# A residual sum moved to GpSimd, and normalisations moved from one group of an MLP to the next

## The chip, the cores and the metric

One core of one Trainium2 chip. The metric is the device time of the whole program in microseconds. The engines are TensorE (PE in the rows; PEld is its weight load), VectorE (DVE), ScalarE (ACT), GpSimd (POOL) and SyncE (SP), which issues most DMAs. Each runs its own program in order, and they wait for each other by semaphores.

## What is computed

One layer of a streaming encoder, for a prompt of 2048 frames and a sample of 32 frames, width 1024, all in float32. Cut to what matters here:

```python
mix = jnp.concatenate([ret_out, diff_out], axis=-1) @ w_out
x = x + rmsnorm(mix, norm_mix_post)

u = rmsnorm(x, norm_ffn_pre) @ w_up
f = jnp.square(jax.nn.relu(u)) @ w_down
x = x + rmsnorm(f, norm_ffn_post)
```

`diff_out` is an attention in which two softmaxes of each of 4 heads are combined: the second, times a ratio, is added to the first; the result weighs the values. `ret_out` is a retention and was computed in an earlier stage.

## The kernel before

Four stages follow each other: retention, the projection of the attention, `mix_phase` (attention of the prompt, output projection, norm and residual: about 905 to 1520 us) and `ffn_phase` (to the end). A tile is 128 rows. A projection is made as three matmuls of split operands (high by high, high by low, low by high), so ScalarE writes high parts and VectorE low parts throughout.

**`mix_phase`.** The loop runs over 64 items n = (t, h), 16 query tiles t by 4 heads h. For item n, VectorE combines the two exponentials in chunks of up to 512 columns (`combine`: L1324 reciprocal, L1326 ratio, L1330), scales the output of item n-1 (`o_scaled`), copies the scores of item n+2 from the banks with their maxima (`copies`, L1303 and L1306), takes the negative maximum (`negmax`) and normalises the head of item n-1 (`mix_head`, L1346). TensorE issues the scores of item n+2, transposes the combined scores of item n (`AT_in`, L1478), does one quarter of the output projection of an earlier tile (`quarter`), more scores, and the weighing of the values. The finished rows of tile t-1 are treated in the rounds of tile t: ScalarE takes the mean square of y, GpSimd the power -1/2 of it (`rstd_y`, L1157), VectorE multiplies (`y_norm`, L1363, in the round h = 2) and adds it to x (`residual`, L1370, in the round h = 3); ScalarE then squares the sum (`meansq_x`) and SyncE stores it. GpSimd's round is: `corner(n+2)`, a memset that waits for all transposes of item n; at h = 2 `rstd_y`; `rstd_o(n-1)` (L1152, needed by `mix_head`); at h = 3 `rstd_x`. In this document tile 4, head 3 is the item t = 4, h = 3. After the loop stand the rest of the last tile and the sample's tile.

**`ffn_phase`.** The 17 tiles are two blocks: 8 prompt tiles, then 8 and the sample's. In a block the hidden width 4096 is walked in 16 groups of 256. For a group TensorE makes units of hidden columns (`up`, L2065; 6 units in block 1), ScalarE `relu` and `hid_hi`, VectorE `square` (L1913) and `hid_lo` (L1919); then `down` (L2101) makes two halves of each tile, in three banks taken in turn in block 1, and VectorE adds them to `facc` (`accumulate`; L1938 copies for group 0, L1940 adds). TensorE's order is `up(s, g+1)`, then `down(s, g)`; `down` may fill a bank again only when `accumulate` has read it. VectorE's order is `hidden` of group g+1, then the `accumulate` of group g.

When block 0 ends, TensorE interleaves its last `down` with the transposes and the first units of block 1. The finished tiles of block 0 are treated in that stretch: `meansq_f` on ScalarE (square of 1024 columns, and the mean), `rstd_f` on GpSimd (L1721), `norm_f` on VectorE (L1899), then on GpSimd the sum with x (L1739), the store (L1651) and the load of x for the tile after next (L1641). GpSimd's order is fixed:

```python
for t in s.tiles[:2]:
    rstd_f(t)
for i, t in enumerate(s.tiles):
    if i + 2 < s.nb:
        rstd_f(t + 2)
```

and then for tile i the waits, the sum, the store and the load. The `accumulate` of block 1, group 0, waits for the store of the same slice of `facc`.

Of the kernel before, what the change touches and what calls it, by code (L numbers as in the profile page):

```python
# [937 lines left out]
def mix_phase(nc, banks, keep, seq, dec, x_p, x_s, q_scratch, ret_scratch, mixd_scratch, k_p, v_p, w_out, gain,  # L938
# [8 lines left out]
    with phase(nc) as ctx:  # L947
# [70 lines left out]
        def rows(j):  # L1018
            return P if j else dec
# [70 lines left out]
        with nc.Block() as block:  # L1090
# [49 lines left out]
            def _(pool):  # L1140
# [24 lines left out]

                corner(0)
# [3 lines left out]
                for n, (t, h) in enumerate(items):  # L1170
                    if n + 2 < ntot:
                        corner(n + 2)
                    if h == 2 and t:
                        rstd_y(t - 1)
                    if n:
                        rstd_o(n - 1)
                    if h == 3 and t:
                        rstd_x(t - 1)
                rstd_o(ntot - 1)
                for j in (nt - 1, nt):  # L1180
                    rstd_y(j)
                    rstd_x(j)
# [106 lines left out]
            def _(dve):  # L1289
# [76 lines left out]
                def residual(j):  # L1366
                    m = rows(j)
                    dve.wait_ge(s_x, 16 * (j + 1))
                    dve.wait_ge(s_yn, j + 1)
                    nc.vector.tensor_tensor(out=xr[0:m, :], in0=xr[0:m, :], in1=y[0:m, :], op=ALU.add).then_inc(s_x1, 1)  # L1370

# [7 lines left out]
                for n, (t, h) in enumerate(items):  # L1379
# [4 lines left out]
                    if h == 2 and t:  # L1384
                        if t == 1:
                            dve.wait_ge(s_gain, 16)
                        y_norm(t - 1)
                    if h == 3 and t:
                        residual(t - 1)
# [6 lines left out]
                    if n:  # L1396
                        mix_head(n - 1)
                o_scaled(ntot - 1)
                mix_head(ntot - 1)
                y_norm(nt - 1)  # L1400
                residual(nt - 1)
                mT_lo(nt)
                y_norm(nt)
                residual(nt)
# [119 lines left out]
def ffn_phase(nc, banks, keep, seq, dec, x1_scratch, w_up, w_down, gain_pre, gain_post, y_p, y_s):  # L1524
# [13 lines left out]
    with phase(nc) as ctx:  # L1538
# [114 lines left out]
        with nc.Block() as block:  # L1653
# [93 lines left out]
            def _(act):  # L1747
# [41 lines left out]
                def hidden(s, g, e, ended=None):  # L1789
                    for i in range(s.ku + 1):  # L1790
                        if i < s.ku:
                            relu(s, g, i, s.units)
                        if i:
                            hid_hi(s, g, e, i - 1, s.units)
                            if ended is not None and i in (1, 2):
                                meansq_f(ended, 5 + i)

                for s in shapes:
# [19 lines left out]
                    else:  # L1818
# [4 lines left out]
                        last = shapes[0]  # L1823
                        meansq_f(last, 0)
# [3 lines left out]
                        meansq_f(last, 1)  # L1828
# [3 lines left out]
                        meansq_f(last, 2)  # L1832
# [3 lines left out]
                        meansq_f(last, 3)  # L1836
# [4 lines left out]
                        meansq_f(last, 4)  # L1841
                        relu(s, 0, 4, fu)
                        hid_hi(s, 0, 0, 4, fu)
                        meansq_f(last, 5)
                        relu(s, 0, 5, fu)
                        hid_hi(s, 0, 0, 5, fu)
# [22 lines left out]
            def _(dve):  # L1869
# [53 lines left out]
                def hidden(s, g, e, ended=None):  # L1923
                    for i in range(s.ku + 1):
                        if i < s.ku:
                            square(s, g, i, s.units)
                        if i:
                            hid_lo(s, g, e, i - 1, s.units)
                            if ended is not None and i in (2, 3):
                                norm_f(ended, 4 + i)  # L1930
# [17 lines left out]
                for s in shapes:  # L1948
# [28 lines left out]
                    else:  # L1977
# [14 lines left out]
                        dve.wait_ge(s_gain_f, 16)  # L1992
                        norm_f(last, 0)
# [3 lines left out]
                        norm_f(last, 1)  # L1997
# [6 lines left out]
                        norm_f(last, 2)  # L2004
# [3 lines left out]
                        norm_f(last, 3)  # L2008
# [4 lines left out]
                        square(s, 0, 4, fu)  # L2013
                        hid_lo(s, 0, 0, 4, fu)
                        norm_f(last, 4)
                        square(s, 0, 5, fu)
                        hid_lo(s, 0, 0, 5, fu)
# [3 lines left out]
                        norm_f(last, 5)  # L2021
                    down_lo(w0 + 4)

# [208 lines left out]
```

## Time and profile before

| | |
|---|---|
| median of 3 runs | 3086.13 us (3081.66 to 3088.68) |
| profiled execution | 3086.13 us, span 3084.4 us, mean granted TensorE clock 0.972 |
| TensorE busy | 2897.8 us, 94% |
| VectorE busy | 1493.9 us, 48% |
| ScalarE busy | 925.3 us, 30% |
| GpSimd busy | 286.0 us, 9% |

The profile is of one execution. Times in rows are microseconds from the start of the span unless marked ns. A row of a timeline has the start, the duration, the engine, the line, the operation with the tiles it writes and reads, how many were merged (x), and in brackets how long the engine stood idle before and for whom. The ends of matmuls are modelled, so TensorE can be marked busy across a short wait.

### The profile page before, as it was taken

To read this page: it belongs to the slowest core of one execution; us is meant where nothing else is said; L and a number is where in the kernel's file an instruction comes from. 1 tells how busy PE (TensorE), PEld (TensorE's weight loads), DVE (VectorE), ACT (ScalarE), POOL (GpSimd) and SP (SyncE) were. 2 spreads that over 40 slices of the span, in tenths; PEclk is the share of its full clock that TensorE was granted. 3 is DMA by queue.
4 is the path that set the end of the run, shared out by engine and by line. 5 is a ranking of instruction groups with operands and counts; after the bars stand their busy time and mean duration, and the time that the engine had idled before them with its cause. 6 is when DMAs were issued, how large, how long until landed. Compare 5 with 4: busy or idle time off the path is not lost.

```text
span 3084.4 us, 39331 instructions
## 1 busy us (share of the span) xinstructions
PE 2897.8 (94%) x14977; PEld 2386.1 (77%) x14977; DVE 1493.9 (48%) x3000; ACT 925.3 (30%) x1838; POOL 286.0 (9%) x420
## 2 busy tenths in 40 slices
PE   5999996899978999999699999999989999999997
PEld 4888885677856777766578888888879899898895
DVE  3223332333236877777444454444465444544446
ACT  3222222222125666666322111211132111121112
POOL 0122211111112111110000000000021000000003
PEclk8999998899989999999799999999999999999998
DMA  4111102332432211110321111111133111111112
GB/s 148 35 34 34 34 21 85 129 120 96 145 104 99 80 59 55 56 37 27 115 83 43 54 45 50 41 54 41 41 118 103 55 41 41 41 46 49 41 55 99
DMA packets 105660, 204.63 MB, mean 66 GB/s; under 512 B 11024, under 2 KB 47888, under 8 KB 105552
## 3 DMA queue, kind: packets, MB, share of 16 engines
q1 hardware_dynamic: 103248, 194.79, 19.1%
q0 software_dynamic: 2304, 8.39, 0.8%
q8 instruction: 69, 1.13, 0.1%
q14 instruction: 39, 0.32, 0.0%
HBM read 168.28 MB, written 34.87 MB: 66 GB/s over the span
## 4 chain that ended last, share of the span: by engine, by line
PE 48%; DVE 2%; DMA 0%; ACT 0%; issue 0%; SPq 0%
PE bank L2101 24%; PE bank L2065 23%; DVE ffn_facc L1899 1%; PE bank L2056 0%; DVE ffn_upl L1873 0%; DVE ffn_facc L1940 0%; DVE ffn_hTl L1892 0%; DVE ffn_x L1886 0%; DMA ffn_raw<-in_w_up_dram 0%; DMA ffn_gain_x<-in_norm_ffn_pre_dram 0%; DVE ffn_dnl L1880 0%; DMA ffn_x<-x_scratch 0%; ACT ffn_hTh L1762 0%; ACT ffn_relu L1782 0%; DVE ffn_facc L1906 0%
## 5 line engine op out<-in xcount | busy, mean ns | idle before, releaser
L1940 DVE TENSOR_TENSOR ffn_facc<-bank,ffn_facc 128x512 f32<-128x512 f32 x510 | 346.1, 689 | 243.7 <-PE bank L2101 242.5
L2065 PE MATMUL bank<-ffn_hTh,ffn_uph 128*128 128x352 f32 (+1 forms) x1280 | 451.0, 352 | 8.7 <-DVE ffn_upl L1873 5.5
L2065 PE MATMUL bank<-ffn_hTl,ffn_uph 128*128 128x352 f32 (+1 forms) x1280 | 449.6, 351 | 0.0
L2065 PE MATMUL bank<-ffn_hTh,ffn_upl 128*128 128x352 f32 (+1 forms) x1280 | 449.3, 351 | 0.0
L2101 PE MATMUL bank<-ffn_dnh,ffn_hidh 128*128 128x512 f32 x1088 | 430.3, 396 | 9.4 <-DVE ffn_dnl L1880 6.2
L2101 PE MATMUL bank<-ffn_dnh,ffn_hidl 128*128 128x512 f32 x1088 | 430.9, 396 | 0.0
L2101 PE MATMUL bank<-ffn_dnl,ffn_hidh 128*128 128x512 f32 x1088 | 429.9, 395 | 0.0
L1913 DVE SCALAR_TENSOR_TENSOR ffn_relu<-bank,ffn_relu 128x352 f32<-128x352 f32 (+1 forms) x160 | 94.6, 591 | 484.4 <-ACT ffn_relu L1782 484.2
L2065 PEld LDWEIGHTS bank<-ffn_hTh,ffn_uph 128*128 128x128 f32 x1280 | 241.1, 188 | 33.7 <-issue 7.7
L2065 PEld LDWEIGHTS bank<-ffn_hTl,ffn_uph 128*128 128x128 f32 x1280 | 241.3, 188 | 23.7
L2065 PEld LDWEIGHTS bank<-ffn_hTh,ffn_upl 128*128 128x128 f32 x1280 | 241.0, 188 | 22.6
L2101 PEld LDWEIGHTS bank<-ffn_dnh,ffn_hidh 128*128 128x128 f32 x1088 | 205.8, 189 | 59.3 <-DVE ffn_dnl L1880 6.9
L1757 ACT ACTIVATE ffn_dnh<-ffn_raw 128x1024 fp32r<-128x1024 f32 x64 | 64.5, 1053 | 616.7 <-PE bank L2101 605.5
L1782 ACT ACTIVATE ffn_relu<-bank 128x352 f32<-128x352 f32 (+1 forms) x160 | 82.8, 517 | 535.7 <-PE bank L2065 535.7
L2101 PEld LDWEIGHTS bank<-ffn_dnl,ffn_hidh 128*128 128x128 f32 x1088 | 205.2, 189 | 47.8
L2101 PEld LDWEIGHTS bank<-ffn_dnh,ffn_hidl 128*128 128x128 f32 x1088 | 205.3, 189 | 47.5
L185 PE MATMUL bank<-retw_whi,retp_hTh 128*128 128x512 f32 x544 | 216.8, 399 | 25.7 <-DVE ret_rope_b L395 16.6
L185 PE MATMUL bank<-retw_whi,retp_hTl 128*128 128x512 f32 x544 | 213.8, 393 | 0.0
L185 PE MATMUL bank<-retw_wlo,retp_hTh 128*128 128x512 f32 x544 | 213.7, 393 | 0.0
L1303 DVE TENSOR_SCALAR_CACHE_REDUCE mix_S<-bank 128x512 f32<-128x512 f32 (+4 forms) x320 | 175.0, 582 | 64.6 <-PE bank L1437 31.5
L185 PE MATMUL bank<-dpw_whi,dpp_hTh 128*128 128x512 f32 x408 | 164.4, 403 | 8.9 <-DVE dpw_wlo L175 8.9
L1203 ACT ACTIVATE mix_S<-mix_S,mix_nm 128x128 f32<-128x128 f32 (+15 forms) x128 | 153.7, 1201 | 45.2 <-DVE mix_nm L1317 44.9
(196 smaller groups left out, 4392.3 us busy)
## 6 DMA issues: line engine op xcount, KB each, us to landing
ffn_raw<-in_w_up_dram SPq DMA_DIRECT2D x64, 512.0 KB, 4.4
ffn_raw<-in_w_down_dram SPq DMA_DIRECT2D x64, 512.0 KB, 4.1
ffn_x<-x_scratch SPq DMA_DIRECT2D x24, 512.0 KB, 4.3
retp_x<-in_x_prompt_dram SPq DMA_DIRECT2D x16, 512.0 KB, 3.6
retw_raw<-in_w_in_dram SPq DMA_DIRECT2D x8, 1024.0 KB, 5.1
dpp_x<-in_x_prompt_dram SPq DMA_DIRECT2D x16, 512.0 KB, 4.9
dp_kst<-in_cache_diff_k_dram SPq DMA_DIRECT2D x32, 256.0 KB, 2.9
mix_xr<-in_x_prompt_dram SPq DMA_DIRECT2D x16, 512.0 KB, 3.3
```

What stands on the lines that cost most here:

```text
L185: last = self.nc.tensor.matmul(out, l[:, k, :], r[:, c, k, :], start=(k == 0 and q == 0), stop=(k == kt - 1 and q == 2))
L1203: nc.scalar.activation(S[n % 2][m][:, 0:width(t)], S[n % 2][m][:, 0:width(t)], ACT.Exp, bias=nm[n % 2][:, m:m + 1], accum_out=l[n % 2][:, ...
L1303: last = nc.vector.tensor_scalar(dst[:, c:c + whole], src[:, 0:whole], 1.0, None, ALU.mult, ALU.max, accum_out=mx[b][:, m, i + 1:i + 2])
L1757: nc.scalar.activation(dnh[:, i, :], raw[i][:], ACT.Copy).then_inc(s_whi, 1)
L1782: nc.scalar.activation(rh[i % 2][:, 0:w], bank[:, 0:w], ACT.Relu).then_inc(s_r, 1)
L1899: nc.vector.scalar_tensor_tensor(out=facc[:, i, :], in0=facc[:, i, :], scalar=rf[:, t:t + 1], in1=gain_b[:], op0=ALU.mult, op1=ALU.mult).t ...
L1913: nc.vector.scalar_tensor_tensor(out=rh[i % 2][:, 0:w], in0=bank[:, 0:w], scalar=0.0, in1=rh[i % 2][:, 0:w], op0=ALU.max, op1=ALU.mult).th ...
L1940: nc.vector.tensor_tensor(out=part, in0=Dn[i % s.rd][:], in1=part, op=ALU.add).then_inc(s_add, 1)
L2065: last = nc.tensor.matmul(bank[:, 0:w], l[:, k, f * P:(f + 1) * P], r[:, k, c:c + w], start=(k == 0 and q == 0), stop=(k == 7 and q == 2))
L2101: last = nc.tensor.matmul(Dn[i % s.rd][:], l[:, c:c + P], r[:, f, n * N:(n + 1) * N], start=(f == 0 and q == 0), stop=(f == FG - 1 and q = ...
```

## The change

In `mix_phase` the function `residual` moves from VectorE to GpSimd: in the loop at h = 2 after `rstd_o`, at the end between `rstd_y` and `rstd_x`. `y_norm` stays on VectorE and moves from behind the first copies to the end of the round h = 2, behind `mix_head`. In `ffn_phase` the `meansq_f` and `norm_f` of block 0 leave the first units of block 1 and are all done in `hidden` of its group 1, two tiles a unit; GpSimd's part keeps its program.

```diff
--- before.py
+++ after.py
@@ -1163,6 +1163,12 @@
                     nc.gpsimd.tensor_tensor(out=keep.rstd_x[0:m, t:t + 1], in0=mean_x[0:m, :], in1=half[0:m, :],
                                             op=ALU.pow).then_inc(s_rx, 1)
 
+                def residual(j):
+                    m = rows(j)
+                    pool.wait_ge(s_x, 16 * (j + 1))
+                    pool.wait_ge(s_yn, j + 1)
+                    nc.gpsimd.tensor_tensor(out=xr[0:m, :], in0=xr[0:m, :], in1=y[0:m, :], op=ALU.add).then_inc(s_x1, 1)
+
                 corner(0)
                 corner(1)
                 nc.gpsimd.memset(half[:], -0.5).then_inc(s_half, 1)
@@ -1174,11 +1180,14 @@
                         rstd_y(t - 1)
                     if n:
                         rstd_o(n - 1)
+                    if h == 2 and t:
+                        residual(t - 1)
                     if h == 3 and t:
                         rstd_x(t - 1)
                 rstd_o(ntot - 1)
                 for j in (nt - 1, nt):
                     rstd_y(j)
+                    residual(j)
                     rstd_x(j)
 
             @block.scalar
@@ -1363,12 +1372,6 @@
                     nc.vector.scalar_tensor_tensor(out=y[0:m, :], in0=y[0:m, :], scalar=ry[0:m, :], in1=gain_b[0:m, :],
                                                    op0=ALU.mult, op1=ALU.mult).then_inc(s_yn, 1)
 
-                def residual(j):
-                    m = rows(j)
-                    dve.wait_ge(s_x, 16 * (j + 1))
-                    dve.wait_ge(s_yn, j + 1)
-                    nc.vector.tensor_tensor(out=xr[0:m, :], in0=xr[0:m, :], in1=y[0:m, :], op=ALU.add).then_inc(s_x1, 1)
-
                 for b in range(2):
                     nc.vector.memset(mx[b][0:CHUNK, :, 0:1], NEG)
                 for buf in (mTh, mTl):
@@ -1381,12 +1384,6 @@
                     if n:
                         o_scaled(n - 1)
                     copies(n + 2, slice(0, 2))
-                    if h == 2 and t:
-                        if t == 1:
-                            dve.wait_ge(s_gain, 16)
-                        y_norm(t - 1)
-                    if h == 3 and t:
-                        residual(t - 1)
                     if h == 1:
                         mT_lo(t)
                     copies(n + 2, slice(2, None))
@@ -1395,13 +1392,15 @@
                         wt.dve_lo(dve, slice(h, h + 1))
                     if n:
                         mix_head(n - 1)
+                    if h == 2 and t:
+                        if t == 1:
+                            dve.wait_ge(s_gain, 16)
+                        y_norm(t - 1)
                 o_scaled(ntot - 1)
                 mix_head(ntot - 1)
                 y_norm(nt - 1)
-                residual(nt - 1)
                 mT_lo(nt)
                 y_norm(nt)
-                residual(nt)
 
             @block.tensor
             def _(pe):
@@ -1792,8 +1791,9 @@
                             relu(s, g, i, s.units)
                         if i:
                             hid_hi(s, g, e, i - 1, s.units)
-                            if ended is not None and i in (1, 2):
-                                meansq_f(ended, 5 + i)
+                            if ended is not None:
+                                for n in range(2 * i - 2, min(2 * i, ended.nb)):
+                                    meansq_f(ended, n)
 
                 for s in shapes:
                     w0 = 2 * G * s.b
@@ -1820,30 +1820,22 @@
                         up_hi(w0 + 1)
                         for t in (8, 9, 10, 11):
                             x_hi(t)
-                        last = shapes[0]
-                        meansq_f(last, 0)
                         relu(s, 0, 0, fu)
                         x_hi(12)
                         hid_hi(s, 0, 0, 0, fu)
-                        meansq_f(last, 1)
                         relu(s, 0, 1, fu)
                         x_hi(13)
                         hid_hi(s, 0, 0, 1, fu)
-                        meansq_f(last, 2)
                         relu(s, 0, 2, fu)
                         x_hi(14)
                         hid_hi(s, 0, 0, 2, fu)
-                        meansq_f(last, 3)
                         relu(s, 0, 3, fu)
                         x_hi(15)
                         hid_hi(s, 0, 0, 3, fu)
                         x_hi(16)
-                        meansq_f(last, 4)
-                        relu(s, 0, 4, fu)
-                        hid_hi(s, 0, 0, 4, fu)
-                        meansq_f(last, 5)
-                        relu(s, 0, 5, fu)
-                        hid_hi(s, 0, 0, 5, fu)
+                        for i in (4, 5):
+                            relu(s, 0, i, fu)
+                            hid_hi(s, 0, 0, i, fu)
                     act.wait_ge(s_u, s.u0 + s.ku)
                     up_hi(w0 + 2)
                     if s.b:
@@ -1926,8 +1918,9 @@
                             square(s, g, i, s.units)
                         if i:
                             hid_lo(s, g, e, i - 1, s.units)
-                            if ended is not None and i in (2, 3):
-                                norm_f(ended, 4 + i)
+                            if ended is not None:
+                                for n in range(max(2 * i - 4, 0), min(2 * i - 2, ended.nb)):
+                                    norm_f(ended, n)
 
                 def accumulate(s, g, tile):
                     for n in range(2):
@@ -1989,37 +1982,31 @@
                         square(s, 0, 0, fu)
                         x_lo(12)
                         hid_lo(s, 0, 0, 0, fu)
-                        dve.wait_ge(s_gain_f, 16)
-                        norm_f(last, 0)
                         square(s, 0, 1, fu)
                         x_lo(13)
                         hid_lo(s, 0, 0, 1, fu)
-                        norm_f(last, 1)
                         accumulate(last, G - 1, 3)
                         norm_x(14)
                         square(s, 0, 2, fu)
                         norm_x(15)
                         x_lo(14)
                         hid_lo(s, 0, 0, 2, fu)
-                        norm_f(last, 2)
                         square(s, 0, 3, fu)
                         x_lo(15)
                         hid_lo(s, 0, 0, 3, fu)
-                        norm_f(last, 3)
                         norm_x(16)
                         accumulate(last, G - 1, 4)
                         x_lo(16)
                         accumulate(last, G - 1, 5)
-                        square(s, 0, 4, fu)
-                        hid_lo(s, 0, 0, 4, fu)
-                        norm_f(last, 4)
-                        square(s, 0, 5, fu)
-                        hid_lo(s, 0, 0, 5, fu)
+                        for i in (4, 5):
+                            square(s, 0, i, fu)
+                            hid_lo(s, 0, 0, i, fu)
                         up_lo(w0 + 2)
                         accumulate(last, G - 1, 6)
                         accumulate(last, G - 1, 7)
-                        norm_f(last, 5)
                     down_lo(w0 + 4)
+                    if s.b:
+                        dve.wait_ge(s_gain_f, 16)
 
                     def step(g, e, last, near):
                         if not last:
```

## Rows read from the trace of the kernel before

**Rows 1.** The page: the span, and each engine's busy time.
```profile
span 3084.4 us, 39331 instructions
...
PE 2897.8 (94%) x14977; PEld 2386.1 (77%) x14977; DVE 1493.9 (48%) x3000; ACT 925.3 (30%) x1838; POOL 286.0 (9%) x420
```

**Rows 2.** Stretches: busy us of PE, PEld, DVE, ACT, POOL; then PEclk, DMA.
```profile
1050.00:1100.00 50.00, 49.42 (x294) 37.23 (x293) 41.41 (x139) 33.31 (x82) 7.91 (x23) 1.00 0.17 59
...
2317.00:2340.00 23.00, 23.00 (x140) 22.34 (x139) 14.17 (x17) 11.60 (x22) 14.09 (x12) 1.00 0.53 184
```

**Rows 3.** Timelines of VectorE and TensorE around tile 4, head 3.
```profile
1033.49 0.34 DVE L1346 SCALAR_TENSOR_TENSOR mix_mix<-mix_osc,mix_rstd_o,kept_subw 128x128 f32<-128x128 f32 x1
...
1034.20 1.01 DVE L1330 SCALAR_TENSOR_TENSOR mix_S<-mix_S,mix_r 128x512 f32<-128x512 f32 x2
...
1035.10 0.74 PE L1478 MATMUL bank<-kept_ident,mix_S 128*128 128x128 f32 x5
```

**Rows 4.** Groups of instructions: count, busy us, mean ns, idle before.
```profile
L1739 POOL TENSOR_TENSOR ffn_facc<-ffn_facc,ffn_x 128x1024 f32<-128x1024 f32 x14 | 33.5, 2390 | 1.2 <-DMA ffn_x<-x_scratch 1.2
...
L1370 DVE TENSOR_TENSOR mix_xr<-mix_xr,mix_y 128x1024 f32<-128x1024 f32 x16 | 19.6, 1222 | 0.4
```

**Rows 5.** Timelines of VectorE and TensorE, tile 12, heads 2 and 3.
```profile
1322.86 1.28 DVE L1363 SCALAR_TENSOR_TENSOR mix_y<-mix_y,mix_ry,mix_gain 128x1024 f32<-128x1024 f32 x1 [4.17 <-POOL mix_ry L1157]
...
1325.42 2.30 PE L1437 MATMUL bank<-mix_KT,mix_qT 64*128 64x512 f32 x8 [0.55 <-DVE mix_S L1303]
1328.26 1.29 PE L1478 MATMUL bank<-kept_ident,mix_S 128*128 128x128 f32 x8 [0.54 <-DVE mix_S L1330]
```

**Rows 6.** Timelines of VectorE and GpSimd in the retention stage.
```profile
323.87 0.68 DVE L395 TENSOR_TENSOR ret_rope_b<-bank,ret_rope 128x512 f32<-128x512 f32 x1
...
324.63 1.29 POOL L326 TENSOR_TENSOR ret_qn<-ret_rope_a,ret_rope_b 128x512 f32<-128x512 f32 x1 [2.60 <-DVE ret_rope_b L395]
```

**Rows 7.** Timelines of GpSimd and VectorE in the turn of the MLP.
```profile
2281.55 2.38 POOL L1739 TENSOR_TENSOR ffn_facc<-ffn_facc,ffn_x 128x1024 f32<-128x1024 f32 x1
...
2282.28 2.73 DVE L1886 SCALAR_TENSOR_TENSOR ffn_x<-ffn_x,kept_rstd_x,ffn_gain_x 128x1024 f32<-128x1024 f32 x1
...
2329.52 0.52 DVE L1913 SCALAR_TENSOR_TENSOR ffn_relu<-bank,ffn_relu 128x352 f32<-128x352 f32 x1 [1.30 <-ACT ffn_relu L1782]
2329.96 1.44 DVE L1919 TENSOR_TENSOR ffn_hidl<-ffn_relu,ffn_hidh 128x352 fp32r<-128x352 f32 x1
```

**Rows 8.** Timelines of VectorE and TensorE, tile 15, head 3.
```profile
1474.43 0.35 DVE L1346 SCALAR_TENSOR_TENSOR mix_mix<-mix_osc,mix_rstd_o,kept_subw 128x128 f32<-128x128 f32 x1 [4.19 <-POOL mix_rstd_o L1152]
...
1476.04 1.29 PE L1478 MATMUL bank<-kept_ident,mix_S 128*128 128x128 f32 x8 [0.75 <-DVE mix_S L1330]
```

**Rows 9.** Two stretches after gaps, and the gap ahead of the second.
```profile
954.00:959.00 5.00, 4.84 (x17) 3.94 (x18) 4.12 (x16) 2.53 (x10) 1.27 (x4) 0.66 0.00 2
...
2296.00:2300.00 4.00, 4.00 (x11) 3.14 (x12) 1.54 (x4) 1.65 (x5) 2.05 (x2) 0.57 0.34 117
...
2295.31 0.68 PE L2056 MATMUL bank<-kept_ident,ffn_x 32*128 32x32 f32 x8 [1.68 <-DVE ffn_x L1886]
```

**Rows 10.** GpSimd's last rounds in the turn (timeline); ScalarE's squares (groups).
```profile
2324.25 2.38 POOL L1739 TENSOR_TENSOR ffn_facc<-ffn_facc,ffn_x 128x1024 f32<-128x1024 f32 x1
...
2328.61 2.39 POOL L1739 TENSOR_TENSOR ffn_facc<-ffn_facc,ffn_x 128x1024 f32<-128x1024 f32 x1
...
L1769 ACT ACTIVATE ffn_junk<-ffn_facc 128x1024 bf16<-128x1024 f32 x17 | 17.9, 1056 | 24.0 <-DVE ffn_facc L1940 24.0
```

**Rows 11.** Timeline of VectorE in the tail of the MLP.
```profile
3058.41 2.74 DVE L1899 SCALAR_TENSOR_TENSOR ffn_facc<-ffn_facc,ffn_rstd_f,ffn_gain_f 128x1024 f32<-128x1024 f32 x1
```

**Rows 12.** Timelines of TensorE and VectorE at `down` of block 1, group 0.
```profile
2336.45 0.39 PE L2101 MATMUL bank<-ffn_dnh,ffn_hidh 128*128 128x512 f32 x1
...
2343.99 0.50 PE L2101 MATMUL bank<-ffn_dnh,ffn_hidh 128*128 128x512 f32 x1 [0.42 <-DVE ffn_facc L1938]
...
2339.79 0.68 DVE L1938 COPY ffn_facc<-bank 128x512 f32<-128x512 f32 x1
```

## The prediction

> **What bounds the kernel now.** I read the page first: TensorE is busy for 2897.8 of 3084.4 us, VectorE 48%, GpSimd 9%, and the slices hold no long stretch in which TensorE is free [rows 1]. So an edit on VectorE, ScalarE or GpSimd changes the time only where TensorE waits for it, and the question is how near to that they are in two places: the mix stage (about 905 to 1520 us) and the turn from the first to the second block of the MLP (about 2250 to 2360 us). The stretches [rows 2] show both: TensorE is busy 49.42 of 50 us in the middle of the mix stage, but VectorE is busy too (41.41); in the turn TensorE is busy for all of 2317 to 2340. Then I read the timeline of each engine around the edited instructions.
>
> **How near VectorE is to TensorE in the mix stage.** For each item TensorE transposes the combined scores (L1478) after VectorE's combine (L1330). From the start of the combine to the transposes it takes 0.90 us where TensorE is waiting: 1034.20 to 1035.10 in tile 4 [rows 3]. The same 0.90 stands at head 3 (the item after `y_norm`) in tiles 2 to 5, 8 to 10 and 12 to 15; in tiles 1, 6, 7, 11 there are 0.4 to 1.4 us more. Little idle is marked there, yet there is no room: a later combine at head 3 moves TensorE by as much.
>
> **Removed in the mix stage.** VectorE loses `residual`, 1.22 us a tile [rows 4]. It sits between the head-3 and head-0 combines. `y_norm` (1.28 us) leaves the middle of the head-2 round. In tiles 12 to 14 VectorE idles 4.2 us ahead of it, since GpSimd reaches `rstd_y` only behind `corner`, which waits for the last transposes: TensorE then shows gaps of 0.55 and 0.54 us and scores stretched by 0.3 [rows 5]. That is 1.4 us a tile on TensorE, 4.2 in the three. The other marked gaps behind head 2 and head 3 add about 1.6 us. If this were all, the mix stage would gain about 6 us.
>
> **Added in the mix stage.** The sum goes to GpSimd, where the same 128x1024 addition of two SBUF tensors takes 2.39 us [rows 4]. GpSimd starts about 0.07 us after the VectorE operation it waits for [rows 6], and `y_norm` now is the last thing VectorE does before the head-3 combine, so the sum runs exactly when that combine wants to start. What happens then, the turn shows [rows 7, 10]: an L1886 that starts inside a GpSimd sum takes 2.73 instead of 1.28 us and ends 1.08 us after the sum; an L1919 that starts inside the sum of 2328.61 takes 1.44 instead of 0.52 and ends 0.40 after it; the L1913 beside it, which reads a bank and one SBUF tensor, keeps its 0.52. All eleven VectorE operations with two SBUF inputs that start inside such a sum behave so, and none that reads a bank does. The combine has two SBUF inputs, so has the small ratio (L1326) before it.
> The Trainium skill ("SBUF — State Buffer", section "Who interferes with whom") says that such an instruction and a GpSimd instruction that reads SBUF exclude each other for the whole of whichever began first. The trace agrees (2.73 against 1.28 us). By that rule the move is a loss of about 21 us in this stage, and without it a gain of about 6.
>
> The price, from the end of `y_norm`: 0.07 to the start, 2.39 of sum, then 0.55 (a 512-wide combine that was already waiting: 0.75 less the 0.20 that waiting operations save) to 1.0 (if the ratio waits too), and 0.15 to TensorE: 3.2 to 3.6 us. Without the sum it is 1.27 (1033.83 to 1035.10). So the transposes come 1.9 to 2.3 us later; I take 2.1. Tile by tile, less the room: tiles 1 to 7 lose 0.9, 1.9, 1.9, 2.1, 1.9, 1.5, 1.1 (tile 1 and 3 by the gap that the missing 1.22 us closes at head 0): 11.3. The missing 1.22 us brings nothing more, as from head 3 to head 0 TensorE has its own 6.0 us of work. In tiles 8 to 11 the wait ahead of `y_norm` (1.6 to 1.9) is saved first, but `mix_head` then waits for `rstd_o`, which follows `rstd_y`: lost 1.4, 1.6, 1.6, 1.2, together 5.8. In tiles 12 to 14 I place `mix_head`'s end at 1324.1, `y_norm`'s at 1325.4 and the transposes at 1328.6 against 1328.26: 0.35 each, 1.0. In tile 15 no scores are left; `y_norm`, which ran in a wait, now starts after `mix_head` and directly ahead of the last combine: 1.2 for it and 2.0 for the sum, 3.2 [rows 8]. At the end `mT_lo` comes 1.2 us earlier, the last residual ends 1.2 later: zero. Sum of the mix stage: **+21**. What lies below: -6 if the sum hides; above: 15 x 2.3 = 35.
> Longer gaps also let TensorE's clock fall: after a gap of 1.99 us the granted clock over 954 to 959 is 0.66 (part of it at 1.2 instead of 2.4 GHz), after the gap at 2295 it is 0.57 [rows 9], matmul pitch 0.43 against 0.23 us for some 8 matmuls, 1.6 us. Gaps of 1.38 and 1.69 us had no fall, so a few of the new ones of 2 us will: bounds 0 and 12 x 1.6 = 19, I take **+4** (nearest to the mixed picture of those rows).
>
> **The turn: removed.** Six `meansq_f` (1.36 us of ScalarE each) and six `norm_f` (1.28 us) leave the first units of block 1; two of each are in group 1 already. TensorE's only gaps beside them are 0.45 at 2285 (the L1886 of [rows 7], held by a sum) and 1.68 at 2295.31 [rows 9], of which 1.2 is the `norm_f` ahead of `norm_x(16)`; the fall of the clock behind it (1.6) may go too. Together -3.2, at least -1.2.
>
> **The turn: added.** All eight of each are now done inside `hidden` of group 1, two a unit. ScalarE has room: two of 1.36 (1.06 for the square and 0.30 for reading the sum and the mean) and 0.96 for `relu` and `hid_hi` are 3.7 us, and TensorE delivers a unit every 3.81 (24 matmuls) [rows 10]. GpSimd has not. Its program is `rstd_f(t+2)`, sum(t), store, next load, so `norm_f(3)` needs sum 0 finished, and `norm_f(7)` sums 0 to 4. One round costs 4.36 us where nothing else holds it (2324.25 to 2328.61) [rows 10]; before, the rounds lay apart because the means came apart. `rstd_f(2)` can come at 2327.9 to 2328.3 (third `meansq_f` at 2327.3); two `norm_f` hold the first sum to 2329.4, `rstd_f(3)` ends at 2333.8, and the rest follow by 4.4: `rstd_f(7)` at 2351.4. Sum 5 begins at once and holds `norm_f(7)` as in the tail, where each takes about 2.8 [rows 11]: it ends at 2354.9, `hid_lo(5)` at 2355.4. Only then does VectorE's queue reach the first `accumulate` of group 0 (L1938), which today begins at 2339.79. TensorE begins that `down` at 2336.45, fills its three banks by 2340.6 and must wait for the first to be read, at 2356.1: 15.6 us against today's gap of 0.42 at 2343.99 [rows 12]. +15.2, and about +2 for the clock after such a wait (pitch 0.43 for some ten matmuls). The stores are no second stall: sum 7 ends near 2361 and lands near 2365, its slice of `facc` is written near 2374. The turn: -3.2 + 15.2 + 2 = **+14**; bounds +10 and +18.
>
> **Sum.** 21 + 4 + 14 = 39 us on the profiled execution, whose own time is 3086.13 us (span 3084.4) and also the median of the three: **3125 us**. VectorE's and ScalarE's tail after the last group is untouched.
>
> **Rivals.**
> A. The combine wins the port, GpSimd's sum falls into the copies from the banks. For it: the ratio starts only about 0.11 us after `y_norm` ends, next to GpSimd's 0.07. Against: the combine has several chunks, and a waiting GpSimd operation got in after one VectorE instruction wherever one is seen. Mix -6 plus 1.2 in tile 15 and 0 to 2 elsewhere, turn +14: about 3096.
> B. The turn's wait is hidden, the mix stage is as forecast: 3086 + 25 - 3 = 3108. It needs the first `accumulate` by 2340.6, fifteen us before my chain.
> C. Faster: VectorE's relief is what counts, nothing collides. The deciding place is GpSimd's round in the turn: at under 2.2 us a round (sum alone is 2.39) `norm_f(7)` would be done before TensorE's banks are full. Then -6 - 3 = 3077.
> D. The stretched gaps lower the clock nearly every tile: 3086 + 21 + 19 + 18 = 3144.
>
> **Chances.** Forecast 0.72, A 0.13, B 0.06, C 0.04, D 0.05. The range that leaves out no more than 2 in 10 runs from A (3094) to a little below D (3138); the forecast's own is 3112 to 3138. Within 0.2% (6 us, about what a measurement of this kernel tells from no change) ends only the low side of A: 0.04; faster 0.04; slower 0.92.
>
> **What would show it.** After: L1370's sum on GpSimd 15 times between a `y_norm` and a head-3 combine, with the ratio or first combine at over 2 us; gaps of about 2 us ahead of L1478 at head 3; in the turn, `rstd_f` 4.4 us apart, the first L1938 some 15 us late, one TensorE gap of about 15 us in `down` of group 0. I am wrong if combines at head 3 keep 0.75 us, or if that gap is missing.

## The result

The changed kernel takes **3141.22 us** (median of 4 runs, 3138.19 to 3142.45), the kernel before beside it 3085.02 us (3081.66 to 3088.68): ratio **1.0183**, 95% interval 1.0169 to 1.0198, or 56.2 us slower. Forecast were 3125 us and 3094 to 3138: the direction was right, the loss was forecast at 39 us and is 56, and the time lies 3 us above the range. The profiled execution took 3139.41 us, its span is 53.2 us longer than that of before, and the working below is made against that.

The span and each engine's busy time on the page of the changed kernel (they answer to [rows 1]):

```profile
span 3137.6 us, 39331 instructions
...
PE 2911.7 (93%) x14977; PEld 2397.1 (76%) x14977; DVE 1516.0 (48%) x2983; ACT 925.8 (30%) x1838; POOL 315.0 (10%) x437
```

VectorE gave 17 sums away and is nevertheless busy for 22 us longer: time in which an instruction is held is counted as busy. The groups show which one (changed kernel; line, engine, operation, count, busy us, mean ns, idle ahead):

```profile
L1335 DVE SCALAR_TENSOR_TENSOR mix_r<-mix_l,mix_rl,kept_nlam 128x1 f32<-128x1 f32 x64 | 46.6, 728 | 2.3
L1891 DVE SCALAR_TENSOR_TENSOR ffn_facc<-ffn_facc,ffn_rstd_f,ffn_gain_f 128x1024 f32<-128x1024 f32 x17 | 41.2, 2436 | 3.3 <-POOL ffn_rstd_f L1720 3.3
...
L1170 POOL TENSOR_TENSOR mix_xr<-mix_xr,mix_y 128x1024 f32<-128x1024 f32 (+1 forms) x17 | 39.8, 2341 | 38.2 <-DVE mix_y L1372 38.2
```

and the same two groups of the kernel before:

```profile
L1899 DVE SCALAR_TENSOR_TENSOR ffn_facc<-ffn_facc,ffn_rstd_f,ffn_gain_f 128x1024 f32<-128x1024 f32 x17 | 30.6, 1812 | 0.0
L1326 DVE SCALAR_TENSOR_TENSOR mix_r<-mix_l,mix_rl,kept_nlam 128x1 f32<-128x1 f32 x64 | 14.1, 220 | 2.3
```

The ratio, one column wide, costs 32.5 us more. It is 0.22 us in 49 items and 2.39 in the 15 that stand at head 3 of tiles 1 to 15. Timelines of VectorE, GpSimd and TensorE of the changed kernel around tile 4, head 3 (they answer to [rows 3]; brackets: idle before, and for whom):

```profile
1038.84 2.39 DVE L1335 SCALAR_TENSOR_TENSOR mix_r<-mix_l,mix_rl,kept_nlam 128x1 f32<-128x1 f32 x1
1038.87 2.34 POOL L1170 TENSOR_TENSOR mix_xr<-mix_xr,mix_y 128x1024 f32<-128x1024 f32 x1 [1.73 <-DVE mix_y L1372]
...
1041.27 1.01 DVE L1339 SCALAR_TENSOR_TENSOR mix_S<-mix_S,mix_r 128x512 f32<-128x512 f32 x2
...
1042.16 0.87 PE L1477 MATMUL bank<-kept_ident,mix_S 128*128 128x128 f32 x5 [2.32 <-DVE mix_S L1339]
```

The ratio ends with the sum, the combine follows, and TensorE, which had no gap here, stands for 2.32 us. Tile 12 is where the forecast had hoped for most (VectorE and TensorE; answers to [rows 5]):

```profile
1350.09 0.69 DVE L1312 TENSOR_SCALAR_CACHE_REDUCE mix_S<-bank 128x512 f32<-128x512 f32 x1 [2.27 <-PE bank L1436]
...
1353.56 1.28 DVE L1372 SCALAR_TENSOR_TENSOR mix_y<-mix_y,mix_ry,mix_gain 128x1024 f32<-128x1024 f32 x1
...
1354.94 2.39 DVE L1335 SCALAR_TENSOR_TENSOR mix_r<-mix_l,mix_rl,kept_nlam 128x1 f32<-128x1 f32 x1
...
1358.27 1.29 PE L1477 MATMUL bank<-kept_ident,mix_S 128*128 128x128 f32 x8 [2.35 <-DVE mix_S L1339]
```

and tile 15 (TensorE; answers to [rows 8]), where `y_norm` and the sum both fall between the last `mix_head` and the last combine:

```profile
1513.42 1.75 PE L1477 MATMUL bank<-kept_ident,mix_S 128*128 128x128 f32 x8 [4.12 <-DVE mix_S L1339]
```

Four stretches of the changed kernel show the clock (busy us of PE, PEld, DVE, ACT, POOL, then PEclk; they answer to [rows 9]). Behind the gap at tile 4 the granted clock is 0.66, so a part of the stretch ran at 1.2 GHz; behind the equally long gap at tile 7 (2.31 us, to 1139.61) it is 1.00, all at 2.4 GHz; behind the transposes at 2332.38, where the kernel before had 0.57, it is 1.00 too; behind the gap in the turn it is 0.50, all at 1.2 GHz:

```profile
1042.00:1047.00 5.00, 4.84 (x17) 4.03 (x18) 4.43 (x20) 3.41 (x10) 1.32 (x4) 0.66 0.28 110
1140.00:1145.00 5.00, 4.96 (x32) 3.88 (x31) 3.68 (x17) 4.59 (x11) 1.12 (x4) 1.00 0.15 61
2333.00:2337.00 4.00, 4.00 (x21) 3.49 (x21) 2.30 (x5) 0.37 (x2) 0.00 (x0) 1.00 0.00 0
...
2391.00:2396.00 5.00, 4.48 (x11) 3.52 (x12) 5.00 (x5) 0.00 (x0) 3.75 (x3) 0.50 0.80 291
```

The turn of the MLP (GpSimd, VectorE, TensorE of the changed kernel; answers to [rows 10] and [rows 12]):

```profile
2363.80 3.07 POOL L1738 TENSOR_TENSOR ffn_facc<-ffn_facc,ffn_x 128x1024 f32<-128x1024 f32 x1
...
2368.32 0.57 POOL L1720 TENSOR_TENSOR ffn_rstd_f<-ffn_meansq_f,ffn_half 128x1 f32<-128x1 f32 x1
2368.86 2.40 POOL L1738 TENSOR_TENSOR ffn_facc<-ffn_facc,ffn_x 128x1024 f32<-128x1024 f32 x1
...
2368.93 3.42 DVE L1891 SCALAR_TENSOR_TENSOR ffn_facc<-ffn_facc,ffn_rstd_f,ffn_gain_f 128x1024 f32<-128x1024 f32 x1 [0.48 <-POOL ffn_rstd_f L1720]
...
2390.79 1.27 DVE L1931 COPY ffn_facc<-bank 128x512 f32<-128x512 f32 x2
...
2332.38 0.68 PE L2043 MATMUL bank<-kept_ident,ffn_x 32*128 32x32 f32 x8 [0.41 <-DVE ffn_x L1878]
...
2391.52 0.79 PE L2088 MATMUL bank<-ffn_dnh,ffn_hidh 128*128 128x512 f32 x1 [15.18 <-DVE ffn_facc L1931]
```

From the fourth tile of the block on, each `norm_f` waits for its power, which stands in GpSimd's program behind the sum and the store of three tiles back, and is then held by the next sum (3.36 to 3.42 us in all five). TensorE fills its banks and stands for 15.18 us.

**Where the 53.2 us are.** I followed the start of the same TensorE instruction in both traces. The transposes of the second item's combined scores come 0.6 us later and those of the last item 37.4; the first of the MLP come 38.2 us later and what stands ahead of the turn 39.2. The turn's last transposes (2295.31 in [rows 9], 2332.38 here) come 37.1 us later, and the matmuls of the next 8 us 35.5 (2303.05 before, 2338.58 here), since the low clock behind that gap is gone; this holds up to the long gap. Everything behind the first group of block 1 comes 53.2 us later, to the end. So the mix stage costs some 38 us and the turn 14.0: 3.7 gained, 17.6 lost, each with its clock.

### The profile page after: what moved, and what is told of

Same layout as the page of the kernel before. It is cut to its first block, busy times and chain, and to the rows that moved or that the text cites. A ratio compares the mean times of both kernels' runs of the same rounds, so it can differ in the third digit from the quotient of the medians.

```text
span 3137.6 us, 39331 instructions
## 1 busy us (share of the span) xinstructions
PE 2911.7 (93%) x14977; PEld 2397.1 (76%) x14977; DVE 1516.0 (48%) x2983; ACT 925.8 (30%) x1838; POOL 315.0 (10%) x437
## 3 DMA queue, kind: packets, MB, share of 16 engines
q1 hardware_dynamic: 103248, 194.79, 18.8%
## 4 chain that ended last, share of the span: by engine, by line
PE 47%; DVE 2%; POOL 1%; DMA 0%; ACT 0%; issue 0%; SPq 0%; POOLq 0%; DVEq 0%
PE bank L2088 24%; PE bank L2052 23%; DVE ffn_facc L1891 1%; PE bank L2043 0%; POOL ffn_facc L1738 0%; DVE ffn_facc L1933 0%; DVE ffn_upl L1865 0%; DVE ffn_hTl L1884 0%; DMA ffn_gain_x<-in_norm_ffn_pre_dram 0%; DMA ffn_raw<-in_w_up_dram 0%; DVE ffn_dnl L1872 0%; POOL ffn_rstd_f L1720 0%; DVE ffn_x L1878 0%; DMA ffn_x<-x_scratch 0%; DVE ffn_facc L1898 0%
## 5 line engine op out<-in xcount | busy, mean ns | idle before, releaser
L2088 PEld LDWEIGHTS bank<-ffn_dnh,ffn_hidh 128*128 128x128 f32 x1088 | 206.7, 190 | 74.4 <-DVE ffn_facc L1931 15.6
```

The costliest lines, as they stand in the source:

```text
L2088: last = nc.tensor.matmul(Dn[i % s.rd][:], l[:, c:c + P], r[:, f, n * N:(n + 1) * N], start=(f == 0 and q == 0), stop=(f == FG - 1 and q = ...
```

## The experiments

The kernel before was measured anew beside them, with medians of 3084.69, 3085.55 and 3084.77 us. Line numbers shift by a few between the kernels.

**1. Each half alone.** The changed mix stage with the MLP of before, and the reverse.

> The changed mix stage with the MLP stage of before. If the two edits add up as the two traces suggest (last combine of the mix stage 37.4 us later, 0.6 of it there at the start), 37 to 38 us over before: about 3122. The ratio of head 3 takes about 2.4 us in tiles 1 to 15. Rival, that the two places lean on each other: a time under 3115 or over 3130.

> The mix stage of before with the changed MLP stage. Theory (GpSimd's rounds of sum, store and load hold back norm_f, so the first copies of group 0 come late): one TensorE gap of 15 us, 14 us over before in all, about 3099. Rival, that the gap came from the shifted mix stage or its clock: within 5 us of before.

Measured: 3126.56 us (3123.16 to 3129.80; ratio 1.0134, 1.0117 to 1.0151) and 3097.69 us (3095.09 to 3102.40; 1.0042, 1.0027 to 1.0056). That is 41.9 and 13.0 us, together 54.9 of the 56.2: the halves add up. TensorE of the second run:

```profile
2352.68 0.79 PE L2089 MATMUL bank<-ffn_dnh,ffn_hidh 128*128 128x512 f32 x1 [15.20 <-DVE ffn_facc L1932]
```

The turn is as forecast; the miss lies in the mix stage alone. The first run is some 4 us above what I had expected. A part of that is the clock: in its trace the gaps at head 3 are those of the changed kernel within 0.03 us (tile 1 apart), but the clock fell behind seven of them (tiles 2, 3, 4, 8, 9, 10 and 14) and not behind five. The stretch behind tile 3:

```profile
1011.00:1016.00 5.00, 4.27 (x14) 3.62 (x15) 3.77 (x18) 3.09 (x9) 0.78 (x3) 0.66 0.26 105
```

**2. The same sum at another moment.** The changed mix stage, `y_norm` at its new place, GpSimd's sum held back until the combine is done, the MLP of before:

```diff
                 for n, (t, h) in enumerate(items):
+                    if h == 3 and t:
+                        pool.wait_ge(s_A, at_before[n + 1])
+                        residual(t - 1)
...
-                    if h == 2 and t:
-                        residual(t - 1)
```

> The changed mix stage, but GpSimd's sum waits for the combine of head 3, so that it runs while VectorE copies scores from the banks; the MLP stage of before. Work, engines and y_norm's place are those of the changed kernel. Theory A (the shared access to SBUF is what costs): the head-3 ratio back at 0.22 us, no gap of 2 us ahead of its transposes, 3078 to 3088. Theory B (the sum is slow on GpSimd and is waited for, or y_norm's new place costs): 3100 or more.

Measured: 3085.70 us (3081.92 to 3089.20; ratio 1.0003, 0.9994 to 1.0013). Some 41 us are gone once GpSimd waits for the combine first. VectorE, TensorE and GpSimd, tile 4, head 3:

```profile
1029.88 0.22 DVE L1336 SCALAR_TENSOR_TENSOR mix_r<-mix_l,mix_rl,kept_nlam 128x1 f32<-128x1 f32 x1
1030.14 1.02 DVE L1340 SCALAR_TENSOR_TENSOR mix_S<-mix_S,mix_r 128x512 f32<-128x512 f32 x2
1031.04 0.74 PE L1478 MATMUL bank<-kept_ident,mix_S 128*128 128x128 f32 x5 [0.15 <-DVE mix_S L1340]
1031.23 2.41 POOL L1170 TENSOR_TENSOR mix_xr<-mix_xr,mix_y 128x1024 f32<-128x1024 f32 x1 [3.04 <-DVE mix_S L1340]
```

The same sum of 2.41 us now costs nothing: VectorE's copies of scores read banks and run beside it, at the 0.69 and 0.35 us that they take without it. So what the mix stage lost is the moment at which the sum runs, not its length nor GpSimd's extra work.

**3. `y_norm` moved, the sum left on VectorE.** The kernel before with one edit:

```diff
-                    if h == 2 and t:
-                        ...
-                        y_norm(t - 1)
...
                     if n:
                         mix_head(n - 1)
+                    if h == 2 and t:
+                        ...
+                        y_norm(t - 1)
```

> The kernel before with one edit: VectorE's y_norm of head 2 is issued behind mix_head instead of between the second and the third chunk's copies; the sum x + y stays on VectorE in head 3's round, and the FFN is that of before. Theory A (the loss of the mix stage is the ratio held up by GpSimd's sum, and y_norm's new place only takes away the cover that would have hidden a part of it): without the sum on GpSimd the ratio takes 0.22 us in all 64 items, the transposes at head 3 come 0 to 0.4 us later in tiles 2 to 11, about 1 us earlier in tiles 12 to 14 and about 1 us later in tile 15, and the kernel takes 3083 to 3088 us. Theory B (y_norm's new place, 1.28 us ahead of the combine, is itself what TensorE waits for): some 0.5 to 1.3 us at each of 15 tiles, 3093 to 3100 us.

Measured: 3086.30 us (3084.74 to 3090.82; ratio 1.0007, 0.9998 to 1.0016). The move alone is worth nothing that can be told, and the trace says why. VectorE and TensorE at tile 8, head 3:

```profile
1154.79 0.36 DVE L1303 TENSOR_SCALAR_CACHE_REDUCE mix_S<-bank 128x192 f32<-128x192 f32 x1 [1.49 <-PE bank L1437]
...
1156.17 0.34 DVE L1346 SCALAR_TENSOR_TENSOR mix_mix<-mix_osc,mix_rstd_o,kept_subw 128x128 f32<-128x128 f32 x1
1156.42 1.28 DVE L1363 SCALAR_TENSOR_TENSOR mix_y<-mix_y,mix_ry,mix_gain 128x1024 f32<-128x1024 f32 x1
...
1158.97 0.63 PE L1478 MATMUL bank<-kept_ident,mix_S 128*128 128x128 f32 x4 [0.18 <-DVE mix_S L1330]
```

and the kernel before at the same item:

```profile
1156.34 1.28 DVE L1363 SCALAR_TENSOR_TENSOR mix_y<-mix_y,mix_ry,mix_gain 128x1024 f32<-128x1024 f32 x1 [1.56 <-POOL mix_ry L1157]
```

VectorE waited 1.56 us ahead of `y_norm`. With `y_norm` out of the way it waits 1.49 us at the same point, now for TensorE's scores, and then has `y_norm` in front of the combine all the same.

The steps at head 3 (start of the item's transposes against before, less the same difference one item earlier), in us:

| tile | 1 | 2 | 3 | 4 | 5 | 6 | 7 | 8 | 9 | 10 | 11 | 12 | 13 | 14 | 15 | sum |
|---|---|---|---|---|---|---|---|---|---|---|---|---|---|---|---|---|
| forecast | 0.9 | 1.9 | 1.9 | 2.1 | 1.9 | 1.5 | 1.1 | 1.4 | 1.6 | 1.6 | 1.2 | 0.35 | 0.35 | 0.35 | 3.2 | 21.3 |
| changed kernel | 1.41 | 2.55 | 2.34 | 2.34 | 2.06 | 1.65 | 2.36 | 2.09 | 2.31 | 2.49 | 2.38 | 0.88 | 1.09 | 1.29 | 3.39 | 30.6 |
| `y_norm` moved alone | -0.94 | 0.38 | 0.17 | 0.18 | 0.06 | 0.03 | 0.21 | -0.08 | 0.14 | 0.33 | 0.21 | -1.29 | -1.09 | -0.87 | 1.22 | -1.3 |

Tile 1 is uncertain by about 1.4 us: with the mix stage of before, its step is -0.06 us in the run of the second half alone and -1.37 in the run with four powers ahead (below). The second row is the third plus 2.17 us (2.39 less 0.22), within 0.2 us, but for tiles 5 and 6, which still had 0.16 and 0.55 us of room. The loss of the mix stage is this one wait, 15 times and nearly whole.

**4. The sum moved, `y_norm` left in place**, the other half of the edit:

> The kernel before with one edit: the sum x + y of the mix stage runs on GpSimd in head 2's round, as in the changed kernel, but y_norm keeps its old place; the FFN is that of before. Theory A (a small VectorE instruction waits for GpSimd's 2.34 us sum if it comes while the sum runs): the sum starts 0.07 us after y_norm ends. In tiles 1 to 6 y_norm ends some 0.4 us ahead of the ratio, so the ratio is held some 1.9 us; in tiles 7 to 10 by 0.7 to 0.1 us, within the 0.9 us that lies between the combine and the transposes or little more; from tile 11 on not at all. Less what lies between in tiles 1, 5 and 6 that is 11 us, with some clock about 14: 3094 to 3101 us, ratio 1.003 to 1.005. Theory B (every sum costs its 2.2 us wherever it stands, since the copies behind it are held instead): 15 x 2.2 less cover, 3110 us or more. Theory C (the place of y_norm, not the sum, made the loss): 3085 us.

Measured: 3104.29 us (3099.92 to 3105.89; ratio 1.0057, 1.0042 to 1.0073), some 3 us above the interval that I gave. In tiles 1 to 6 the ratio takes 2.11 to 2.13 us, 1.9 more than alone, as expected. Tiles 8 to 10 cost 1.25, 0.99 and 0.70 us and tile 15 2.12, which I had put at next to nothing. GpSimd and VectorE at tile 8, head 3:

```profile
1169.03 1.61 POOL L1152 TENSOR_TENSOR mix_rstd_o<-mix_head_stats,mix_half 128x1 f32<-128x1 f32 x1
1170.15 0.35 DVE L1312 TENSOR_SCALAR_CACHE_REDUCE mix_S<-bank 128x192 f32<-128x192 f32 x1
...
1170.60 2.37 POOL L1170 TENSOR_TENSOR mix_xr<-mix_xr,mix_y 128x1024 f32<-128x1024 f32 x1
...
1170.79 0.36 DVE L1312 TENSOR_SCALAR_CACHE_REDUCE mix_S<-bank 128x192 f32<-128x192 f32 x1
...
1171.52 1.60 DVE L1355 SCALAR_TENSOR_TENSOR mix_mix<-mix_osc,mix_rstd_o,kept_subw 128x128 f32<-128x128 f32 x1
```

`y_norm` holds GpSimd's one-column power for 1.61 us (0.55 where nothing does), so the sum starts later than I had said; and it is `mix_head`, not the ratio, that it then holds (1.60 us for 0.34). The copy from a bank between them keeps its 0.36. In tiles 1 to 6 the reciprocal, which reads one SBUF tensor, keeps its 0.16 us inside a sum. The mechanism stands, in both directions; my placing of the sum was wrong because I had left out what stands ahead of it on GpSimd.

**5. The sum in four pieces** of 256 columns in the changed mix stage, the MLP of before:

```diff
-                    nc.gpsimd.tensor_tensor(out=xr[0:m, :], in0=xr[0:m, :], in1=y[0:m, :], op=ALU.add).then_inc(s_x1, 1)
+                    for q in range(4):
+                        c = slice(q * 256, (q + 1) * 256)
+                        last = nc.gpsimd.tensor_tensor(out=xr[0:m, c], in0=xr[0:m, c], in1=y[0:m, c], op=ALU.add)
+                    last.then_inc(s_x1, 1)
```

> The changed mix stage with the FFN of before, with one edit: GpSimd's sum x + y is issued as four sums of 256 columns instead of one of 1024. Theory A (a VectorE instruction with SBUF operands alone waits for the one GpSimd instruction that is under way, and gets in before the next): the ratio is held by the first quarter alone, 0.5 to 0.7 us instead of 2.39, and the combines then alternate with the other three quarters, so the head-3 transposes come about 1 us earlier than in the run with the changed mix stage alone: some 15 us less than its 3126.56, 3107 to 3115 us. Theory B (VectorE waits until GpSimd has nothing more of this kind to do): the ratio takes about 2.5 us again and the time stays at 3124 to 3130 us. Theory C (each alternation costs so much that nothing is saved): ratio at 0.6 us, first combine at over 2 us, 3120 us or more.

Measured: 3104.02 us (3101.99 to 3107.17; ratio 1.0064, 1.0046 to 1.0082), 22.5 us below the changed mix stage with one sum. VectorE, GpSimd and TensorE at tile 7, head 3:

```profile
1125.76 0.77 DVE L1338 SCALAR_TENSOR_TENSOR mix_r<-mix_l,mix_rl,kept_nlam 128x1 f32<-128x1 f32 x1
1125.79 3.67 POOL L1172 TENSOR_TENSOR mix_xr<-mix_xr,mix_y 128x256 f32<-128x256 f32 x4 [3.17 <-DVE mix_y L1375]
1126.56 2.31 DVE L1342 SCALAR_TENSOR_TENSOR mix_S<-mix_S,mix_r 128x512 f32<-128x512 f32 x2
1127.89 0.63 PE L1480 MATMUL bank<-kept_ident,mix_S 128*128 128x128 f32 x4 [1.11 <-DVE mix_S L1342]
```

The ratio is held by the first piece only, 0.77 or 0.78 us in 14 of the 15 items; then the two engines take turns (four pieces take 3.67 us in place of 2.34, two combines 2.31 in place of 1.41). So the wait is for the one instruction under way. In tile 10 the order is the other: the pieces start late, at 1244.64, for a reason that the trace does not show; ratio and first combine keep their 0.22 and 0.75 us, and TensorE's gap is 0.27 us:

```profile
1244.31 0.22 DVE L1338 SCALAR_TENSOR_TENSOR mix_r<-mix_l,mix_rl,kept_nlam 128x1 f32<-128x1 f32 x1
```

The run is 3 us below what I had expected at best. The gaps at head 3 of its tiles 2 to 14 are 0.3 to 1.5 us, and the granted clock stays at 2.4 GHz there, where the clock of the changed mix stage (first run) fell seven times, at 1.6 us each: 11 us, which my estimate had left out. The waiting itself saves 13 us: 18.8 at the first transposes of head 3, less 5.5 at the later ones, which from tile 4 on wait 0.35 to 0.7 us for the second combine.

**6. GpSimd's order in the turn.** The second half alone, with the powers raised four tiles ahead of the sums, and then all eight ahead:

```diff
-                    for t in s.tiles[:2]:
+                    ahead = 2 if s.b else 4     # then 8
+                    for t in s.tiles[:ahead]:
                         rstd_f(t)
...
-                        if i + 2 < s.nb:
-                            rstd_f(t + 2)
+                        if i + ahead < s.nb:
+                            rstd_f(t + ahead)
```

> As turn_only, but for block 0 GpSimd computes rstd_f four tiles ahead instead of two. Theory (GpSimd's order is the chain): norm_f(7) then needs three sums instead of five finished, the first copy of group 0 comes some 8 us earlier, the gap falls from 15 to about 7 us: 3092. Rival (the load of squares and norms on ScalarE and VectorE inside group 1 is what delays): gap and time as turn_only, 3099. Third: the stores, pushed later, hold the copies instead, and the gap comes back in pieces: 3095 to 3099.

> The mix stage of before and the changed FFN, with one edit: in block 0 GpSimd raises all eight means to the power -1/2 before its first sum, instead of keeping two tiles ahead. Theory A (the stall is GpSimd's row of eight sums with their stores and loads, some 32 us from the first to the last, and leading the powers only moves its end to the stores): no norm_f waits or is held, the first accumulate of group 0 comes by 2341 us and the 15 us gap of TensorE is gone; but the first sum starts only at about 2332, the last near 2363, its store lands near 2367 where the copy of tile 7 is due at 2360, so VectorE and then TensorE wait 7 to 10 us for stores later in down of group 0: 3091 to 3098 us. Theory B (the order of GpSimd's program alone made the stall): no wait for a store, the 3.2 us of the removed work are gained: 3080 to 3085 us.

Measured: 3094.44 us (3090.97 to 3097.62; ratio 1.0031, 1.0020 to 1.0043) and 3097.36 us (3093.01 to 3098.35; 1.0041, 1.0026 to 1.0056). TensorE with four ahead, and TensorE and VectorE with eight ahead:

```profile
2345.64 0.80 PE L2090 MATMUL bank<-ffn_dnh,ffn_hidh 128*128 128x512 f32 x1 [9.96 <-DVE ffn_facc L1933]
```

```profile
2338.37 0.79 PE L2090 MATMUL bank<-ffn_dnh,ffn_hidh 128*128 128x512 f32 x1 [4.69 <-DVE ffn_facc L1933]
...
2351.02 1.29 DVE L1933 COPY ffn_facc<-bank 128x512 f32<-128x512 f32 x2 [4.91 <-DMA out_dram<-ffn_facc]
2353.99 1.29 DVE L1933 COPY ffn_facc<-bank 128x512 f32<-128x512 f32 x2 [1.68 <-DMA out_dram<-ffn_facc]
2358.96 1.29 DVE L1933 COPY ffn_facc<-bank 128x512 f32<-128x512 f32 x2 [3.68 <-DMA out_dram<-ffn_facc]
```

Ahead by four, the first gap shrinks from 15.20 to 9.96 us, not to the 7 that I had expected: the sums that are now free to start hold the last three `norm_f` at 3.36 to 3.42 us each. Ahead by eight, 4.69 us are left of it (I had said none; the first sum still holds a `hid_lo`, 2.27 us, and the second the last `norm_f`, 3.40), and five copies wait 15.8 us in all for the stores of their slices. In the traces the turn costs 14.1 us with two powers ahead, 8.0 with four and 10.8 with eight (the shift of TensorE against before, from ahead of the turn to behind the first group); the medians differ by 3 us and their intervals overlap. The stall comes from the row of eight sums, stores and loads, 31 to 32 us from the start of the first sum to that of the last; its order moves the wait between the powers and the stores and takes away a part of it at best. That a shorter row would remove the stall is not shown: no run shortened it.

**7. The parts that gained, together.** The kernel before with the sum on GpSimd behind the combine, and `y_norm` behind `mix_head` in tiles 12 to 14 only:

```diff
-                    if h == 2 and t:
+                    if h == 2 and t and t not in (12, 13, 14):
                         ...
                         y_norm(t - 1)
...
                     if n:
                         mix_head(n - 1)
+                    if h == 2 and t in (12, 13, 14):
+                        y_norm(t - 1)
```

> The kernel before with the mix stage's sum x + y on GpSimd behind the next item's combine, and y_norm moved behind mix_head in tiles 12 to 14 only; the FFN is that of before. Theory A: the steps at head 3 of tiles 12 to 14 are -1.3, -1.1 and -0.9 us as in the run with y_norm moved everywhere, those of +0.1 to +0.4 us in tiles 2 to 11 and of +1.2 us in tile 15 are gone, and the room that the sum leaves on VectorE gives 0.7, 0.25 and 0.26 us at head 0 of tiles 2 to 4: 3079 to 3082 us, ratio 0.998 to 0.9995. Rival: the sum behind the combine holds the copies of the next item instead, which nothing covers in the early tiles: 3085 us or more.

Measured: 3082.88 us (3079.66 to 3087.54; ratio 0.9992, 0.9983 to 1.0001). The trace has every step as expected (-1.29, -1.08 and -0.88 us at head 3 of tiles 12 to 14, 0.0 in the others but -0.03 to 0.07, tile 1 apart); the time is 0.9 us above the 3082 that I had expected at most, and its interval reaches past 1: that it is faster than the kernel before is not shown.

## Why the prediction missed

**What bounds the kernel, and that little room hides there:** right. The 0.90 us from combine to transposes is 0.89 to 0.90 at head 3 of tiles 3 to 15 of the changed kernel.

**The collision of sum and combine:** right in kind. In each of the 15 items the ratio ends with the sum, after 2.39 us. The Trainium skill ("SBUF — State Buffer", section "Who interferes with whom") says that a VectorE instruction with two SBUF inputs and a GpSimd instruction that reads SBUF exclude each other for the whole of the one that holds the port; the trace agrees (2.39 us in place of 0.22). Of the operations held in the turn of the kernel before, the prediction counts eleven; its trace has thirteen with two SBUF inputs that start inside a sum, twelve of them held and one, which starts 0.19 us before the sum's end, hardly (0.57 us for 0.52). Rival A (the combine gets in first) did not occur in the changed kernel, and once in run 5 (tile 10); rivals B and C did not occur.

**The price of it in the mix stage, +21:** this step failed. The steps at head 3 are 30.6 us, and 1.3 come back at head 0 of tiles 2 to 4, so it is **+29.3**. Nearly all of the 8 us lie in tiles 7 to 14: 14.9 us measured against my 1.1, 5.8 and 1.0. In tiles 8 to 11 I had booked 0.5 to 0.9 us of VectorE's wait ahead of `y_norm` as saved; run 3 shows nothing saved there (-0.08 to 0.33), because the copies behind `y_norm` wait for TensorE's scores until about the same moment. In tile 7 `y_norm` had filled such a wait for scores without my seeing it; behind `mix_head` its 1.28 us use up the 0.99 us of room that I set against the sum. In tiles 12 to 14 1.1 us are saved, where I took 1.8. Tiles 1 to 6 (12.35 us, less the 1.3) were 0.9 above my 10.2, and tile 15 was right (3.39 for 3.2), and so was the price of one collision (2.17 us for the held ratio, for 2.1).

**The clock, +4:** too small, and no fixed number. Behind the gaps of tiles 4, 8, 9, 10 and 14 the next item comes 1.6 us later yet: 8.0 us. The unit price of 1.6 us was right; the number of falls, which I had left between 0 and 12, was not two or three but five. It is not given by the length of the gaps: the first run of the experiments had seven with the same gaps, 11 us. Rival D had them at nearly every tile, and in the turn 4 us more than came.

**The turn, +14:** right, at 14.0. The gap is 15.18 us for my 15.6, the gain 3.7 for 3.2 (the gaps of 0.45 and 1.68 us became none and 0.41, and the low clock behind the second is gone), the whole loss with the clock 17.6 for 17.2. The powers came 4.3 to 5.4 us apart for my 4.4.

**The sum** of 39 thus lacked 8 us of waiting and 4 of clock in the mix stage. The rest of the 53.2, about 2 us, lies at the borders of the stages, where traces differ by as much with the same code (the first transposes of the mix stage, behind unchanged stages, come between 1.5 us earlier and 3.0 later than before in the traces of these runs). The 3 us between that and the 56.2 of the medians are the single executions'.

## What to carry to other kernels

Before an elementwise operation goes to GpSimd, look at what VectorE runs in the 2.3 us after it becomes ready: if it is an instruction with two SBUF inputs on the critical path, even one of a single column, up to the whole sum is added to the path, and one wait that holds the sum back behind it (run 2) takes all of it away. An engine's idle time is saved by moving an instruction only if what stands next in its queue was ready: follow the queue to the next semaphore before you book it. And when a stall comes from a row of rounds on a slow engine, reordering moved it here and left 8 to 11 of its 14 us.

## What the hardware showed beyond the forecast

- The exclusion works against GpSimd too: its one-column power, started 0.08 us after a `y_norm` of 1.28 us, takes 1.61 us for 0.55 (run 4, tile 8).
- Which VectorE instructions are held is visible in one item of run 4: while a sum ran from 1170.60, copies from banks kept 0.36 us and `mix_head` (two SBUF tensors) took 1.60 for 0.34.
- An instruction marked as starting 0.03 us ahead of the sum was held by it, so the marked starts don't tell who came first.
- Of the eleven gaps of 2.3 to 2.7 us in tiles 1 to 14, five were followed by a lowered clock, with 1.6 us lost each time; those of 0.3 to 1.5 us in tiles 2 to 14 of run 5 were not. In the first run of the experiments the same gaps were followed by seven, and in run 4 one gap of 2.00 us by one, so the length of a gap alone does not tell.
